# Other slots for the layer B tiles and for the output units of the block before

**Profile.** One profiled execution on the slowest core, in us unless ns is written; L12 is line 12 of the kernel. 1 busy time (PEld: TensorE's weight loads), 2 busy tenths in 40 slices (PEclk: granted clock), 3 DMA queues, 4 the chain that ended last, 5 costly groups with the idle time before them and its releaser, 6 DMA issues.

```text
span 868.8 us, 14953 instructions; the slowest of 8 cores (857.9 to 868.8 us)
## 1 busy us (share of the span) xinstructions
PE 783.0 (90%) x4716; PEld 458.2 (53%) x4716; DVE 589.7 (68%) x893; ACT 479.1 (55%) x743; POOL 363.1 (42%) x321
## 2 busy tenths in 40 slices
PE   2899999898898999999998999999898999896783
PEld 1444468444343577566444487576343468762462
DVE  1366562458778783646998785555899786568977
ACT  4323340546776864446865764527774765268852
POOL 4004441102765643114665645113574554125672
PEclk9999999999999999999999999999999999999996
DMA  9997999999795799894999699894989792700004
GB/s 173 185 161 136 192 173 206 180 162 168 123 197 74 105 188 190 175 150 64 148 162 224 94 168 172 178 164 67 138 143 179 137 194 30 118 1 0 1 25 170
DMA packets 103021, 119.79 MB, mean 138 GB/s; under 512 B 2464, under 2 KB 97568, under 8 KB 102944
## 3 DMA queue, kind: packets, MB, share of 16 engines
q0 software_dynamic: 78816, 79.43, 64.5%
q1 hardware_dynamic: 24128, 39.40, 14.7%
HBM read 183.57 MB, written 14.68 MB: 228 GB/s over the span
## 4 chain that ended last, share of the span: by engine, by line
PE 49%; DVE 21%; DMA 12%; issue 9%; ACT 6%; POOL 1%; DVEq 1%; ACTq 0%; SPq 0%; POOLq 0%
PE ps L904 10%; PE ps L871 8%; PE ps L882 7%; PE ps L951 6%; PE ps L929 6%; DMA stg<-a_pk 6%; PE ps L921 5%; DVE XC L1444 4%; DVE THI L1497 4%; DMA vw<-a_pk 3%; DMA x<-xa 2%; DVE TH L1398 2%; PE ps L856 2%; DVE GU L1402 2%; PE ps L963 2%
## 5 line engine op out<-in xcount | busy, mean ns | idle before, releaser
L882 PE MATMUL ps<-hTA,stg 128*128 128x512 bf16 x1024 | 237.7, 386 | 16.8 <-DVE TH L1398 10.4
L882 PEld LDWEIGHTS ps<-hTA,stg 128*128 128x128 bf16 x1024 | 99.3, 99 | 137.6 <-issue 31.4
L777 POOL TENSOR_TENSOR vn<-TH,GU 128x512 bf16<-128x512 f32 x64 | 87.3, 1364 | 126.0 <-DVE TH L1409 124.2
L1444 DVE SCALAR_TENSOR_TENSOR XC<-ps,par_sb,XC 128x511 f32<-128x511 f32 x144 | 107.7, 748 | 15.2
L904 PE MATMUL ps<-stg,vn 128*128 128x256 bf16 x1024 | 114.7, 273 | 2.2 <-POOL vn L777 1.2
L904 PEld LDWEIGHTS ps<-stg,vn 128*128 128x128 bf16 x1024 | 100.0, 98 | 15.7 <-issue 3.0
L921 PE MATMUL ps<-hTB,winB 128*128 128x512 bf16 x384 | 90.7, 379 | 4.8 <-DVE XC L1444 2.9
L929 PE MATMUL ps<-hTB,winB 128*128 128x512 bf16 x384 | 88.9, 382 | 3.7 <-DVE TH L1409 2.0
L687 POOL DMA_DIRECT2D stg<-a_pk x56 | 51.9, 929 | 77.3 <-PE ps L904 32.5
L792 POOL TENSOR_TENSOR AQ<-AT 128x512 f32<-128x512 f32 x42 | 47.5, 1146 | 71.1 <-ACT AT L1111 71.1
L1132 ACT ACTIVATE vn<-ps 128x512 bf16<-128x512 f32 x64 | 37.1, 593 | 64.1 <-PE ps L871 64.0
(11 more groups left out here) (126 smaller groups left out, 1180.1 us busy)
## 6 DMA issues: line engine op xcount, KB each, us to landing
stg<-a_pk POOLq DMA_DIRECT2D x56, 1024.0 KB, 12.7
xa<-x SPq DMA_DIRECT2D x40, 512.0 KB, 8.9
stg<-b_out POOLq DMA_DIRECT2D x12, 768.0 KB, 10.3
x<-xa SPq DMA_DIRECT2D x12, 512.0 KB, 9.6
winB<-b_in POOLq DMA_DIRECT2D x4, 1536.0 KB, 38.2
out<-xa SPq DMA_DIRECT2D x12, 512.0 KB, 5.5
vw<-a_pk POOLq DMA_DIRECT2D x4, 1024.0 KB, 23.0
rt<-x SPq DMA_DIRECT2D x4, 512.0 KB, 7.7
```

The lines of the kernel that those rows point to most:

```text
L777: e.tensor_tensor(out=vn[:, :, cc * 128:(cc + 1) * 128], in0=TH[cc % 2][:, :].rearrange("p (j t) -> p j t", j=4), in1=GU[cc % 2][:, :].rea ...
L882: ins = e.matmul(b[:, :], lhsT=wt[:, h, dk, n0:n0 + 128], rhs=hTA[:, dk, :], start=(dk == 0), stop=(dk == 7))
L1444: ins = e.scalar_tensor_tensor(out=xc_buf(m)[:, sh:512], in0=x_bank(m)[:, 0:512 - sh], scalar=par[:, P_CW + t * 12 + c:P_CW + t * 12 + c + 1],
```

**Old kernel.**

- times, us: 874.09, 869.02, 871.96 (median 871.96)
- span of the profiled execution, us: 868.8, slowest core (857.9 to 868.8 over the cores)
- PE (matmul) busy: 783.0 us, 90%
- DVE busy: 589.7 us, 68%
- ACT busy: 479.1 us, 55%
- POOL busy: 363.1 us, 42%
- DMA: 119.79 MB, mean 138 GB/s

**Computes.**

```python
def rms_norm(x, w):
    y = x * lax.rsqrt(jnp.mean(x * x, axis=-1, keepdims=True) + RMS_EPS)
    return y * w

def chunked_sgu_mixer(h, w_in, ln_w, ln_b, w_s, b_s, w_out):        # layer A
    u, v, g = jnp.split(h @ w_in, 3, axis=-1)                       # 1024 -> 3 * 2048
    u = jax.nn.gelu(u)
    v = layer_norm(jax.nn.gelu(v), ln_w, ln_b)
    v = v.reshape(B, S // 128, 128, 8, 256)
    s = jnp.einsum('gts,bnsgc->bntgc', w_s * causal, v) + b_s.T[None, None, :, :, None]
    return (u * s.reshape(B, S, 2048) * jax.nn.silu(g)) @ w_out

def rglru_mixer(h, ...):                                            # layer B
    xb, g = jnp.split(h @ w_in, 2, axis=-1)                         # 1024 -> 2 * 1536
    xc = conv_b + sum over 4 taps of conv_w[k] * shifted xb
    r = sigmoid(xc @ gate_a_w + gate_a_b)                           # 12 heads of 128
    i = sigmoid(xc @ gate_x_w + gate_x_b)
    log_a = -8 * r * softplus(-lam)
    a = exp(log_a)
    bterm = sqrt(-expm1(2 * log_a)) * i * xc
    hseq = scan of h = a * h + bterm along the sequence
    return (hseq * silu(g)) @ w_out

x = x + chunked_sgu_mixer(rms_norm(x, w0))
x = x + rglru_mixer(rms_norm(x, w1))
return rms_norm(x, w_f)
```

**Patch.** Two tables get other numbers. In stage 1 the first three tiles start at slots 8, 10 and 13 where they started at 10, 12 and 14, and the ninth at 26 where it was 27. In stage 2 the tiles from the second to the seventh move on by one or two slots. In stage 3 the fourth to the sixth move on by one or two, and the ninth from 27 to 26. The output units go from slots 9 to 15 to slots 9 to 16, so that the final norm of that block begins one slot later. Nothing is added or left out.

```diff
-X_K = ((10, 12, 14, 16, 18, 20, 22, 24, 27, 29, 31, 33),
-       (8, 10, 11, 13, 16, 18, 21, 24, 27, 29, 31, 33),
-       (9, 10, 12, 13, 16, 18, 22, 24, 27, 29, 31, 33))
+X_K = ((8, 10, 13, 16, 18, 20, 22, 24, 26, 29, 31, 33), (8, 11, 12, 14, 17, 20, 22, 24, 27, 29, 31, 33), (9, 10, 12, 14, 17, 20, 22, 24, 26, 29, 31, 33))
...
-OB_K = (9, 10, 11, 12, 12, 13, 14, 15)
-
+OB_K = (9, 9, 11, 13, 14, 15, 15, 16)
 OB_LAST = (1, 1, 2, 2, 3, 3, 3, 4)
```

**Outcome.** The kernel now needs 0.52% less time.

The changed kernel takes 866.64 us (median) beside 871.89 us of the kernel before; the ratio is 0.9948, 95% interval 0.9925 to 0.997. It is a little faster, by 0.5%. In some executions the cores of one die ran at a lower clock (one of 958.14 us was such); they count in the medians and not in the ratio, so the ratio is not quite the quotient of the medians.

The account below looks back on a forecast made before the run. PE was taken to bound the kernel, with only its idle time to win. Gains of 2.2 us (stage 1) and 2.7 us (stages 2 and 3) less 2 us lost made 2.9 us less: 869.0 us, between 863.5 and 874.5.

Parts of the forecast that it names:

- Only PE's idle time can be won: Whole kernel: PE bounds it, busy 783.0 of 868.8 us; no work is removed, so only its idle time can go.
- Stage 1 gives 2.2 us by moving two scans out of slot 16: Stage 1, first u and g slots: scans go to slot 14, where DVE has room; about half of 4.5 us idle back.
- Stages 2 and 3 get back 2.7 us because taps and scans meet less, and give 2 back: Early windows: scans to slot 18, tiles to 17 and 20; about half of 2.54 + 2.95 us back, 2 us lost.
- as was feared: Stage 2: tiles at 20, 22, 24 and two scans at 24, where PE lacked 1.94 us; part of the 2 us loss.
- The output units near the normalisation cost 3 us a stage: Stages 2 and 3: units in slots 15, 16 hold y region, weight buffers, DVE longer; about 3 us each, 878 us; slower 0.12.

**Why the prediction was right in its range and wrong in its places.**

The gain is one stage's: stage 3 went from 196.8 to 191.8 us. There VectorE's normalisation of v no longer has GpSimd's products beside it and takes 2.98 us instead of 5.34, and TensorE lost a wait of 2.95 us and the half clock that came with it.

The forecast was 869.0 us, between 863.5 and 874.5, with 0.56 on no change beyond 0.5% and 0.32 on faster. Measured were 866.64 us against 871.89 us, ratio 0.9948 (0.9925 to 0.997): inside the range and on the forecast side, but 5.2 us where 2.9 us had been added up, and just beyond 0.5%, in the case that had been given 0.32 and not in the likeliest. That the sum came so near is partly luck: one of its gains did not come, and another came larger and from another cause.

- **"Only PE's idle time can be won"; half right.** The term that was put at nothing is the clock. The kernel before lost 3.3 us of idle and 1.7 us of half clock in slots 16 to 19 of stage 3 (the first u and g slots); both went to 0, and stage 3 went from 196.8 to 191.8 us, mean of the 8 cores. Over the whole of stage 3 that was 3.0 us of clock and 1.9 us of idle time. No other stage gained. From stage 1 on the stages of the two traces differ by +0.1, +0.8, -5.0 and +0.1 us, 4.0 us in all; stage 0, which has nothing changed, was 1.3 us longer, so the profiled executions differ by 2.7 us on the mean of the cores and 3.1 us on the slowest, where the medians of all executions differ by 5.2 us.
- **"Stage 1 gives 2.2 us by moving two scans out of slot 16"; wrong.** Stage 1 went from 187.6 to 187.7 us. On cores 0 to 3 it took 187.6, 186.8 and 187.4 us in the three kernels with its new slots, and 185.8 to 188.9 us in the four with the old ones, 187.2 and 187.3 us on the mean. The two scans took 1.28 us each there. The u and g slots did become 1.7 us shorter (the normalisation of v too went from 4.89 to 3.82 us, since GpSimd's products of slot 16 had been beside it), but the v slots became 1.8 us longer. ScalarE has to load tables, make decays and roots, and only then writes the bf16 copy that the gates of the tile in slot 13 wait for (core 0, PE, then ACT of the changed kernel):

```profile
197.03 0.38 PE L936 MATMUL ps<-XCB,waB 128*128 128x512 bf16 x1 [2.57 <-ACT XCB L1217]
...
191.73 1.28 ACT L1226 ACT_TABLE_LOAD   x1
193.02 1.33 ACT L1226 ACTIVATE AQ<-AQ,sixt 128x512 f32<-128x512 f32 x2
194.38 1.28 ACT L1129 ACT_TABLE_LOAD   x1
195.67 0.60 ACT L1129 ACTIVATE vn<-ps 128x512 bf16<-128x512 f32 x1
196.16 0.62 ACT L1217 ACTIVATE XCB<-XC 128x512 bf16<-128x512 f32 x1
```

  PE waited 2.57 us here, and on six of the eight cores a stretch of 3.4 us at half clock began between 197 and 205 us. The step looked at room on DVE alone; in the v slots it was ScalarE's order that ended the wait. The half clock stretch that began at 261 to 269 us on seven cores went in exchange.
- **"Stages 2 and 3 get back 2.7 us because taps and scans meet less, and give 2 back"; the sign was right, the mechanism was not.** Stage 2 went from 198.8 to 199.6 us: what was gained was given back in slots 24 and 25, as was feared (PE idle there 2.4 us before, 3.9 us after), and four cores had a stretch at half clock that began between 464 and 469 us. Stage 3 gave 5.0 us, and for another reason than the meeting of taps and scans: of the 7.00 us that VectorE was busy while PE lacked 2.95 us, 611 to 618 us, 5.2 us were the normalisation of v.
- **What it was in stage 3: GpSimd's products beside VectorE's normalisation of v, and an order in which they could not simply go elsewhere.** In the kernel before, the y products and squares of slot 16 made the normalisation last 5.34 instead of 2.98 us and PE waited 2.95 us for the residual add behind it, then ran at half clock. With four products of the same size put beside the normalisation of the changed kernel it took 6.84 us, PE idled 3.9 us in slots 16 to 19, and stage 3 became 5.5 us longer. That products beside the normalisation cost this much is shown; how the 5.0 us divide between their going and the output unit that now stands in slot 16 is not. The Trainium skill, page "SBUF — State Buffer", section "Who interferes with whom", says that VectorE in a 2-port mode and GpSimd exclude each other for whole instructions. The trace agrees roughly: 0.80 us alone, 1.52 to 1.65 us beside products of 1.0 to 1.5 us.
- **Neither part of the change does it alone.** The two depend on each other through the order in a slot. With the output units moved alone the kernel took 1.0174 of the time before: GpSimd waited 10.50 us for the last unit in slot 16, and the tanh of the g tiles behind it in the same slot. With the tiles moved alone it took 1.0059: in stage 2 ScalarE waited 5.03 us in slot 17 for y products, squares of the final norm came next, and the gates in slot 19 waited 5.6 us for its bf16 copy; with the output units moved too these gates waited 0.8 us. On cores 0 to 3 stages 2 and 3 together were 9.0 us longer, 4.9 us longer, and with both moved 4.2 us shorter.
- **Taking the products away in the old order was no cure.** Held back until v was normalised, they left the first four u and g slots of stage 3 only 0.9 us shorter; with the y products behind the squares these were 0.7 us longer, the normalisation at 2.98 us in both. The wait went over to ScalarE (3.45 us for the y products in the second of them). Over all executions cores 0 to 3 took 865.2 and 867.2 us, against 866.0 and 866.1 us of the kernel before beside them. In the profiled execution with GpSimd held, PE idled 2.1 us less in stage 3 and the clock cost 1.5 us more, so what the idle time alone would give is open. The tiles that start later put squares and g tiles in slot 17; that this makes room for y products that come late in slot 16 is read from the timelines.
- **"The output units near the normalisation cost 3 us a stage" was the named way to slower.** Alone they cost 6.8 us in stage 2 and 2.2 us in stage 3. They did hold the y region longer, but the normalisation took 2.98 us; the loss came through GpSimd's y products, which waited for the region, and the tanh behind them. The prediction did not see that the tiles' part of the change takes it away.

Open is what took away the second half clock stretch of stage 3, at 655 to 665 us, which had cost 1.3 us; no run isolates it, and PE idled 1.0 us more in the same slots (20 to 31). Which of the single slot numbers are needed was not tried.

**What to carry to other kernels.**

When work is placed by slots, follow each engine's order within the slot, not only the busiest engine's load: a product that waits for a moved matmul holds back all that stands behind it on its engine. Two shifts that each lose can win together, so a schedule change of two parts is to be judged whole, and taken apart only to learn why. Count what a wait of PE costs in clock beside its own length. Look for GpSimd work that overlaps VectorE's bf16 passes, and then for who needs that work next before it is moved.

**What the hardware showed that was not expected.**

A normalising instruction of VectorE, 128x512 bf16, took 0.80 us alone and 1.52 to 1.83 us beside GpSimd products. The products grew as well: a square from 1.04 to 1.49 us, the products that were added to the changed kernel from 1.26 to 1.53 us. When products stood against all four normalising instructions both sides seem to have taken turns: 6.84 us in all, 1.71 us each. A tiny instruction suffered too: the 128x4 one ahead of it took 1.16 us instead of 0.17. A wait of PE of 2.95 us in stage 3 came with a stretch at the 1.2 GHz level (granted clock 0.50) on seven of eight cores of the kernel before, which cost 1.7 us more; the eighth had the same wait and no such stretch. A wait of 2.57 us in stage 1 of the changed kernel came with one on six of eight cores. Where the idle time was split into waits of 0.5, 1.85 and 1.4 us, with GpSimd held, the stretch came about 20 us later, on three of four cores.
